# Rotating the expert loop of a hybrid attention and mixture-of-experts layer by two weight units

## The edit

Six edits, all in and around the expert loop.

1. **Rotation.** The units are numbered anew (`UNIT_PLACE`). u0, u1, u4, u5 are the first half of glu and lin, u6 to u9 the second half, u10 and u11 the second product with activation half 0. u2 and u3 (`LATE`) are the second product with activation half 1 of the block before, and stand after u0 and u1 of the next block (`second_half`). The last pair is used after the loop.
2. **Order on ScalarE and VectorE.** `act_high` and `act_low` of half 1, `hidden` of half 1 and the token columns move into the next block, between its first units; `y_out(b-1)` moves from behind u1 to behind u8 on ScalarE, since y is complete only after u3 of block b. A semaphore `row_free` takes the place of ScalarE's wait for the scatter. TensorE's wait before u0 asks for the first half of the token columns only.
3. **Weights** are laid out on the host as `w_units`, 12 units of an expert one behind the other, each a contiguous 1 MB: a source row is 8 KB instead of four runs of 2 KB.
4. **Activation.** `e_sig` = Silu(1.702 * glu) straight from PSUM on ScalarE; VectorE does one min/max of lin (the 1 is in the bias) and one operation min(`e_sig`, constant) * `e_lin`. The 1.702 is divided out in `y_out`. VectorE has two operations a half instead of four.
5. **Second bias** leaves the loop: gate weights by expert (`gate_rows`, two VectorE operations before the loop) are transposed after it (four transposes, one ScalarE copy), multiplied by b_mlp2 (eight float32 matmuls of 32 rows x 512 columns), and VectorE adds eight pieces to X ahead of `add_expert`.
6. The bias preparation before the loop has 2048 columns instead of 3072, with one addition of 1 to half of them.

The core of the diff:

```diff
+UNIT_PLACE = ([(0, g, 0, g * FF) for g in range(2)] + [(1, g, 4, g * 512) for g in range(2)]
+              + [(0, g, 4, g * FF) for g in range(2)]
+              + [(0, g, k, g * FF + 512) for k in (0, 4) for g in range(2)]
+              + [(1, g, 0, g * 512) for g in range(2)])
+LATE = (2, 3)
...
-                sp.dma_start(w_land[u][:, :].rearrange("p (k n) -> p k n", k=4), rows[:, k:k + 4, col:col + 512]).then_inc(ld_u[u], 16)
+                sp.dma_start(w_land[u][:, :], A["w_units"][bass.ds(e, 1), u].rearrange("a p n -> p (a n)")).then_inc(ld_u[u], 16)
...
             def expert_block(b):          # TensorE
+                pe.wait_ge(xgT_set, b * 2 + 1)
+                wait_for(pe, sig_c, b * 2 - 1)
+                wait_for(pe, lin_c, b * 2 - 1)
+                add_bias(b, bank[0:2], 0)
+                first = isinstance(b, int)
+                use_unit(b, 0, xgT_hi, xgT_lo, bank[0:2])
+                use_unit(b, 1, xgT_hi, xgT_lo, bank[0:2], 1 + len(LATE) if first else 1)
+                if not first:
+                    second_half(b)        # waits actT_c, then u2, u3
                 pe.wait_ge(xgT_set, b * 2 + 2)
+                for u in (4, 5):
                     use_unit(b, u, xgT_hi, xgT_lo, bank[0:2])
+                wait_for(pe, sig_c, b * 2)
+                wait_for(pe, lin_c, b * 2)
                 add_bias(b, bank[2:4], 512)
+                for u in (6, 7):
                     use_unit(b, u, xgT_hi, xgT_lo, bank[2:4])
+                turn_act(b, 0)
                 pe.wait_ge(gath, b * 16 + 32)
                 turn_rows(0)
+                for u in (8, 9):
+                    use_unit(b, u, xgT_hi, xgT_lo, bank[2:4])
                 pe.wait_ge(xgT_set, b * 2 + 3)
                 turn_rows(1)
+                pe.wait_ge(actT_c, b * 2 + 1)
+                wait_for(pe, y_set, b * 2)
+                for u in (10, 11):
+                    use_unit(b, u, actT_hi, actT_lo, bank[6:8])
                 turn_act(b, 1)
...
             def y_out(b):                 # ScalarE
-                act.wait_ge(used, (b + 1) * UNITS_BLK)
+                act.wait_ge(used, (b + 1) * UNITS_BLK + LATE[-1] + 1)
+                act.wait_ge(row_free, b + 1)
...
             def expert_block(b):          # ScalarE, b > 0
                     split_unit(b, 0)
+                    token_high(b * 2 + 1, 0)
                     split_unit(b, 1)
+                    split_unit(b, 2)
+                    silu_glu(b - 1, 1)
+                    split_unit(b, 3)
+                    token_high(b * 2 + 2, 1)
+                    split_unit(b, 4)
+                    act_high(b - 1, 1)
+                    split_unit(b, 5)
+                for u in (6, 7, 8):
+                    split_unit(b, u)
+                    y_out(b - 1)
+                split_unit(b, 9)
+                split_unit(b, 10)
+                silu_glu(b, 0)
+                split_unit(b, 11)
                 act_high(b, 0)
...
             def hidden(b, half):          # VectorE
-                nc.vector.tensor_scalar(e_glu[:, :], glu[:, :], LIMIT, None, ALU.min).then_inc(glu_c, 1)
-                nc.vector.tensor_scalar(e_lin[:, :], lin[:, :], LIMIT, -LIMIT, ALU.min, ALU.max).then_inc(hid_read, 1)
-                nc.vector.scalar_tensor_tensor(out=e_lin[:, :], in0=e_lin[:, :], scalar=1.0, in1=e_glu[:, :], op0=ALU.add, op1=ALU.mult).then_inc(lin_c, 1)
-                nc.vector.tensor_tensor(e_act[:, :], e_lin[:, :], e_sig[:, :], ALU.mult).then_inc(act_c, 1)
+                nc.vector.tensor_scalar(e_lin[:, :], bank[2 * half + 1][:, :], LIMIT + 1.0, 1.0 - LIMIT, ALU.min, ALU.max).then_inc(lin_c, 1)
+                nc.vector.scalar_tensor_tensor(out=e_act[:, :], in0=e_sig[:, :], scalar=SILU_TOP, in1=e_lin[:, :], op0=ALU.min, op1=ALU.mult).then_inc(act_c, 1)
...
+            for c in range(C):            # TensorE, after the loop
+                for g in range(2):
+                    nc.tensor.matmul(bank[2 * c + g][:, :], gate_cols[0:E, c * P:(c + 1) * P], b2_rows[0:E, g * 512:(g + 1) * 512],
+                                     start=True, stop=True).then_inc(b2_out, 1)
```

More of the change, by code:

```diff
@@ L526, in every_block, with last_block @@
             return nb
+        def last_block(eng):
+            return eng.value_load(n_blocks[0:1, 1:2], min_val=E - 1, max_val=MAXBLK - 2)
         def bc(ap, m):
@@ L611, in _, with expert_of @@
             sp.wait_ge(tab_ready, 4)
-            def load_units(b):
-                e = sp.value_load(blk_expert[0:1, bass.ds(b, 1)], min_val=0, max_val=E - 1)
-                for u in range(UNITS_BLK):
-                    load_unit(e, b, u)
+            def expert_of(b):
+                return sp.value_load(blk_expert[0:1, bass.ds(b, 1)], min_val=0, max_val=E - 1)
             nb = sp.value_load(n_blocks[0:1, 0:1], min_val=E, max_val=MAXBLK - 1)
             with sp.Fori(1, nb) as b:
-                load_units(b)
-            sp.wait_ge(used, nb * UNITS_BLK)
+                before, e = expert_of(b - 1), expert_of(b)
+                for u in range(UNITS_BLK):
+                    load_unit(before if u in LATE else e, b, u)
+            end = last_block(sp)
+            last = expert_of(end)
+            for u in LATE:
+                load_unit(last, end + 1, u)
+            sp.wait_ge(used, nb * UNITS_BLK + LATE[-1] + 1)
+            sp.dma_start(b2_rows[0:E, :], A["b_mlp2"]).then_inc(ld_b2, 16)
             sp.dma_start(g_fin[:, :], A["g_final"].to_broadcast([P, D])).then_inc(ld_g, 16)
@@ L1756, in _ @@
             for c in range(C):
+                add_second_bias(c)
+            for c in range(C):
                 dve.wait_ge(ld_fin[c], 16)
+                dve.wait_ge(b2_added, 2 * c + 2)
                 add_expert(c, 0)
```

201 lines of the change are left out of this document (107 added, 94 removed).

## The computation

```
...
logits = (hf @ w_router + b_router)
top_val, top_idx = lax.top_k(logits, TOP_K)
wts = jax.nn.softmax(top_val, axis=-1)
...
def expert_block(args):
    xb, e = args                          # up to 128 tokens of one expert
    hid = xb @ w_mlp1[e] + b_mlp1[e]      # 1024 -> 2048
    glu = jnp.minimum(hid[:, :D_FF], SWIGLU_LIMIT)
    lin = jnp.clip(hid[:, D_FF:], -SWIGLU_LIMIT, SWIGLU_LIMIT)
    act = glu * jax.nn.sigmoid(SWIGLU_ALPHA * glu) * (lin + 1.0)
    return act @ w_mlp2[e] + b_mlp2[e]    # 1024 -> 1024
...
```

## Where the time went without the edit

| | |
|---|---|
| median of 3 runs | 2314.77 us (2314.17 to 2316.72) |
| span of the profiled execution | 2312.5 us |
| between that span and the median of the runs | 2.3 us |
| TensorE busy | 2002.8 us, 87% |
| VectorE busy | 1544.4 us, 67% |
| ScalarE busy | 1098.8 us, 48% |
| GpSimd busy | 226.4 us, 10% |
| mean granted TensorE clock | 0.944 |
| DMA, share of 16 engines by the main queue | 58.0% |
| bytes moved | 491.91 MB |

### Its profile

How to read it: one execution, slowest core, us unless ns; L and a number is a source line. 1 busy time by engine, 2 the same in 40 slices (tenths; PEclk the granted TensorE clock), 3 DMA queues, 4 the chain that set the end, 5 groups by cost and what they waited for, 6 DMA issues and landing times.

```text
span 2312.5 us, 25029 instructions
## 1 busy us (share of the span) xinstructions
PE 2002.8 (87%) x8753; PEld 1503.6 (65%) x8753; DVE 1544.4 (67%) x1425; ACT 1098.8 (48%) x1057; POOL 226.4 (10%) x135
## 2 busy tenths in 40 slices
PE   6998799899998886699898998989899898998981
PEld 3454685476666665577677776777777777776771
DVE  1026675652234363688888888888888888888885
ACT  2022323352113323266666666666666666666662
POOL 0000000000000000112121111211112121121210
PEclk9999797799999996699999999999999999999996
DMA  3421000142222243389988898998989999898854
GB/s 127 150 73 37 1 1 1 55 143 76 87 95 73 76 139 146 137 302 335 326 314 314 313 332 315 323 328 315 338 300 322 323 316 330 302 335 322 315 181 194
DMA packets 244241, 491.91 MB, mean 213 GB/s; under 512 B 15154, under 2 KB 15492, under 8 KB 243588
## 3 DMA queue, kind: packets, MB, share of 16 engines
q1 hardware_dynamic: 234836, 474.50, 58.0%
q0 software_dynamic: 9360, 16.80, 2.0%
HBM read 486.27 MB, written 22.28 MB: 220 GB/s over the span
## 4 chain that ended last, share of the span: by engine, by line
PE 64%; DVE 14%; ACT 8%; issue 3%; DMA 2%; ACTq 0%; POOL 0%; SPq 0%; DVEq 0%; POOLq 0%
PE bank L968 14%; PE bank L969 13%; PE bank L970 13%; DVE w_lo L1603 6%; ACT w_hi L1198 5%; PE bank L657 5%; PE bank L681 3%; PE bank L683 3%; PE bank L682 3%; PE bank L666 2%; PE bank L955 2%; PE bank L941 1%; PE bank L650 1%; DVE X L1746 1%; ACT xgT_hi L1220 1%
## 5 line engine op out<-in xcount | busy, mean ns | idle before, releaser
L1603 DVE TENSOR_TENSOR w_lo<-w_land,w_hi 128x2048 fp32r<-128x2048 f32 x384 | 860.3, 2288 | 143.0 <-ACT w_hi L1198 142.9
L1198 ACT ACTIVATE w_hi<-w_land 128x2048 fp32r<-128x2048 f32 x384 | 708.9, 1908 | 13.5 <-DVE blk_expert L1683 13.5
L968 PE MATMUL bank<-w_hi,xgT_hi 128*128 128x512 f32 x1024 | 423.3, 413 | 65.6 <-DVE w_lo L1603 65.6
L969 PE MATMUL bank<-w_hi,xgT_lo 128*128 128x512 f32 x1024 | 404.2, 395 | 0.0
L970 PE MATMUL bank<-w_lo,xgT_hi 128*128 128x512 f32 x1024 | 403.5, 394 | 0.0
L968 PEld LDWEIGHTS bank<-w_hi,xgT_hi 128*128 128x128 f32 x1024 | 195.1, 190 | 124.1 <-DVE w_lo L1603 79.1
L968 PE MATMUL bank<-w_hi,actT_hi 128*128 128x512 f32 x512 | 213.5, 417 | 58.8 <-DVE actT_lo L1710 52.7
L970 PEld LDWEIGHTS bank<-w_lo,xgT_hi 128*128 128x128 f32 x1024 | 195.1, 191 | 42.5
L969 PEld LDWEIGHTS bank<-w_hi,xgT_lo 128*128 128x128 f32 x1024 | 195.7, 191 | 38.8
L970 PE MATMUL bank<-w_lo,actT_hi 128*128 128x512 f32 x512 | 200.6, 392 | 0.0
L969 PE MATMUL bank<-w_hi,actT_lo 128*128 128x512 f32 x512 | 200.1, 391 | 0.0
(11 more groups left out here) (355 smaller groups left out, 2747.1 us busy)
## 6 DMA issues: line engine op xcount, KB each, us to landing
w_land<-in_w_mlp_dram SPq DMA_DIRECT2D x384, 1024.0 KB, 5.7
wslot<-in_w_in_dram SPq DMA_DIRECT2D x11, 2048.0 KB, 7.9
wslot<-in_w_kv_x_dram SPq DMA_DIRECT2D x4, 2048.0 KB, 8.6
yk<-expert_rows SPq DMA_DIRECT2D x4, 2048.0 KB, 14.6
wslot<-in_w_out_dram SPq DMA_DIRECT2D x2, 2048.0 KB, 7.7
wslot<-in_w_q_x_dram SPq DMA_DIRECT2D x2, 2048.0 KB, 7.8
wslot<-in_w_o_x_dram SPq DMA_DIRECT2D x2, 2048.0 KB, 8.0
X<-in_x_dram SPq DMA_DIRECT2D x4, 512.0 KB, 5.7
```

What stands on the lines that cost most here:

```text
L968: nc.tensor.matmul(t[:, :], hi[:, k, :], wh, start=False, stop=False)
L969: nc.tensor.matmul(t[:, :], lo[:, k, :], wh, start=False, stop=False)
L1198: nc.scalar.activation(w_hi[:, u % HI_RING, :], w_land[u][:, :], ACT.Copy).then_inc(hi_set, 1)
L1603: nc.vector.tensor_tensor(w_lo[u][:, :], w_land[u][:, :], w_hi[:, u % HI_RING, :].bitcast(F32), ALU.subtract).then_inc(lo_set, 1)
```

## Forecast, written ahead of the run

Stalls from the order of work bound the kernel before; afterwards the gather cycle would pace 37.0 us blocks. Span 2312.5 - 126.2 (loop) - 0.5 (preparation) + 0.3 (end) = 2186.1, plus 2.3 for the median: 2188 us, range 2142 to 2243.

## Measured

New time over old: 0.9397, so faster.

The changed kernel takes 2175.99 us, the median of four runs (2168.22 to 2176.80); the kernel before took 2314.47 us beside it (2313.37 to 2316.72). The ratio is 0.9397, 95% interval 0.9378 to 0.9416: 138.5 us faster. I had forecast 2188 us and a range of 2142 to 2243.

The account below looks back on a forecast made before the run.

Parts of the forecast that it names:

- the gather is in time: Rival in the loop: gather lands in 5.7 us or the copy is not held up, no stall, 2142 us; chance 0.17.
- Landing and stall: Loop period of 37.0 us, with the gather landing 6.9 us after issue and TensorE standing 1.5 us at turn_rows.
- Start: Before the loop: block 0 begins at 951.7 instead of 953.51; end of u3 in block 1 43.2 us later, at 994.9.
- Last stretch: Behind block 31, without a bias or u0 and u1 but with a 1.6 us wait for actT: 32.7 us.
- Clock: In the loop: half of the 7.4 us lost today to halved clock after stalls is kept, as the stall is shorter.
- End: After the loop: the second bias stays covered by the loads of yk, cost 0.3 us; up to 5.5 if not.
- the 0.5 of the head: Before the loop: the bias preparation, shorter by about a third, gains 0.5 us.
- The bound of 12.7 us for the end: After the loop: b_mlp2 landing, eight matmuls at up to 6.9 us and the last addition: over 12.7 us after y_out at the latest.
- The rival of a later gather: In the loop: gather lands in 8.3 us, or VectorE's order adds a similar wait; 43 us more, 2231; chance 0.22.
- The layout is worth nothing by itself: Weight loads: a block needs 354 GB/s; 2 KB runs give 364 and long runs 429, either enough.
- a later gather beside long runs: In the loop: longer weight packets would lengthen a gather's wait beside them, towards the upper end of 5.7 to 8.3 us.
- The 36.0 us of margin: Weight loads: with the old 2 KB runs at 364 GB/s a block takes 36.0 us, leaving 1 us of margin.

Follow-up runs that it names:

- e1: The changed kernel, with GpSimd issuing the next gather before it waits for y of the block before and scatters it: 2144.20 us, 0.9262 of before.
- e3: The changed kernel with the old weight layout, source rows of 2 KB, four for each partition and unit: 2193.47 us, 0.9492 of before.
- e4: The kernel before with only the weight layout changed, contiguous 1 MB units and 8 KB source rows: 2315.23 us, 1.0007 of before.
- e2: The changed kernel with y_out behind the split of u9 instead of in front of it, on ScalarE: 2321.54 us, 1.0030 of before.
- e8: e1 with the gate rows transposed ahead of block 0 and b_mlp2 loaded during the loop: 2139.81 us, 0.9243 of before.
- e7: The changed kernel with the gather issued ahead of the scatter and source rows of 2 KB: 2137.76 us, 0.9238 of before.
- e12: The kernel before with only the new activation, Silu from PSUM and two VectorE operations a half: 2318.01 us, 1.0011 of before.
- e6: The changed kernel with the old activation, Sigmoid on ScalarE and four VectorE operations a half: 2210.14 us, 0.9533 of before.
- e10: e1 with the old activation, four VectorE operations a half: 2187.13 us, 0.9443 of before.
- e5: The changed kernel with b_mlp2 back in the loop, one more bias pair a block ahead of u10, nothing after the loop: 2189.46 us, 0.9451 of before.
- e11: The changed kernel with 2 KB source rows, the old activation and the second bias in the loop, leaving the rotation: 2210.27 us, 0.9555 of before.
- e9: The changed kernel with a GpSimd memset of an unused 128x1024 piece between the scatter and the copy of cur_in: 2173.65 us, 0.9396 of before.

## Looking back

### Why the prediction was right, point by point

**The mechanism held.** The gather behind the scatter behind y is the cycle that sets the pace: it is the only wait left on TensorE, and e1, in which the gather passes the scatter and nothing else differs, runs at TensorE's own 35.5 us. The rival "the gather is in time" gave 2142 us for a kernel without the wait; e1 took 2144.2.

**The size: 12 us too high.** That is against the medians. Against the spans (2186.1 forecast, 2166.1 measured) it is 20.0, since the profiled execution is 7.8 us shorter than the median. The terms of the 20.0 are:

- *Landing and stall.* The cycle's 37.0 us measured 36.61, with the gather landing in 6.5 us in place of 6.9 and a stall of 0.9 in place of 1.5. Thirty periods: 11.8 us. I had taken the median of before, beside 2 KB runs; e3, with 2 KB runs in the new order, has 7.1 and 37.2 us a block. That 6.9 fitted to 0.4 us was partly luck: no row said what the new order would do to the landing, and its median is 8.3 us with 8 KB runs in the old order (e4) and 8.5 with `y_out` one split later (e2), which would have been a period of 38 us or more.
- *Start.* Block 0 begins 7.8 us before the forecast 951.7. Of the 9.6 us against before, 3.1 stood already at the norm's first operation, which the change does not touch; 1.5 are a shorter landing of the first gather (4.19 for 5.72), 1.6 a shorter copy ahead of it (below), 1.6 the half of the token columns that it need not wait for, and the rest lies in the router and the shorter bias preparation. To the end of u3 in block 1 it then takes 1.5 us more than I summed: together 6.3 us.
- *Last stretch.* 31.9 for 32.7: 0.8 us.
- *Clock.* I had kept 3.7 us on top of the periods. The measured mean of 36.61 holds what there was, one block of 39.28 us (1.6 of it by the clock): 3.7 us less.
- *End.* Forecast +0.3, measured +2.4. The eight float32 matmuls were mis-sized: my 0.43 us was that of one record, and a float32 matmul leaves two, so 16 records are 6.9 us at full clock; they took 12.4, partly at half clock. The load ahead of them landed sooner than forecast (2.3 us for 4.9), which hid part of it: 2.3 + 12.4 + 0.7 = 15.4. The additions cannot run ahead of them, and the cover by `yk` was gone by 2.4 us. The price was small, and e8 shows that it can be had back.

11.8 + 6.3 + 0.8 + 3.7 = 22.6 us less in front of the last `y_out`; with 2.1 more behind it and the 0.5 of the head, which the start holds already, 20.0.

Two sums of mine do not close. The bound of 12.7 us for the end is 4.9 + 6.9 + 0.7 = 12.5, and the upper end of the range, 2231 + 5.5 + 3.7, is 2240 and not 2243. Neither changes the outcome. The rival of a later gather also rested on a wrong reading: the weight loads do not stand in the same queue as the gather; the page of the kernel before has 474.50 MB on q1 and the rows' 16.80 MB on q0.

**"The layout is worth nothing by itself"** was right as it stands (e4) and incomplete: in the new order it is worth 17.5 us (e3), since it shortens the gather's landing there, and nothing again when the gather is in time (e7). My doubt, a later gather beside long runs, came true in the old order, where nothing waits for it (e4), and the opposite came true in the new one (e3). The 36.0 us of margin was no limit.

**The activation** I costed by VectorE's sum and at nothing for TensorE. Alone that is so (e12). In the new order it is worth 34 us (e6), by two mechanisms that I did not have. About 9 us are a floor of 36.9 us under the period, set by `e_act` of half 1, which comes 1.4 us later; with the gather in time the same floor costs 1.4 us a block (e10). Most of the rest are ten late landings, four of them with a lower clock behind.

**The second bias** was worth what its pair costs on the cycle (e5): 13.5 us in the medians, 14.0 by its 0.45 us.

The parts do not add up: taken back one at a time in the new order they are worth 17.5 + 34 + 13.5 = 65 us, and all three together 34 (e11). Two reasons are in the traces. The landing is one term for two of the edits: its mean is 7.1 to 7.2 us in e3, e6 and e11 alike, 6.55 in the changed kernel, so putting both back lengthens it once. And the floor of 36.9 us under e6 is no floor in e11, whose periods are 37.3 us and more by the landing and the bias pair. What is not settled is why the landings of e6 are regular in e11 (6.8 to 7.5 us after the first period) and scattered in e6 (6.2 to 9.5).

### What to carry to other kernels

When a step is moved later, list what stands behind it on its queue: here a scatter that waits for y held a gather that had been free to go, and letting the gather pass is worth another 32 us (2144 in place of 2176). The best versions are e7 and e8, 2138 and 2140 us, 0.924 of before; both edits together were not run.

Price a step by the cycle that it lies on, and then ask for that price again for each other order of the work: layout and activation are worth nothing before the rotation, 17.5 and 34 us after it. And a stall of TensorE costs more than its length as soon as the clock falls behind it.

### What the runs showed of the hardware

- **A stall and the clock.** In the 30 periods between the first `y_out` and the one before the last the granted clock falls to half once in the changed kernel, behind a wait of 1.98 us at `xg`, once each in e3 and e11 (2.61 and 2.53), twice in e5 (4.09 and 4.02), four times in e6 (2.69 to 3.85) and in 26 of 30 periods of e2 (3.2 to 5.3). Each time TensorE's work to the next end of u3 is 1.3 to 2.8 us longer than the 23.5 us it takes otherwise (23.9 in e5 and e11). The length of the wait alone does not tell: e6 has waits of 2.53, 2.62 and 2.67 and e2 four of 3.2 to 3.5 without a fall. Regular waits of 0.9 and 1.4 us (after, e3) and of 0.8 us for `e_act` (e10) leave the clock at 1.00.
- **A one-column copy on GpSimd** lasts until VectorE's low part ends: 2.33 us, with 0.99 us of memset ahead 1.44 (e9), and 1.92 where it starts 0.41 us after the low part (e2). Ahead of block 0 it took 1.76 us in the kernel before and 0.19 in the changed one, in the chain:

```profile
934.83 0.19 POOL cur_in L1852
```

- **The landing of a gather** depends on the order and on the layout of the loads beside it, and not on the layout in one direction. Medians over the loop, 8 KB and 2 KB runs: 6.5 and 7.1 us in the new order (after, e3), 6.9 and 7.1 with the gather first (e1, e7), 8.3 and 7.0 in the old order (e4, before). In e2, where it is issued at another point of the block, 8.5 with 8 KB runs.
- **The rate of the loads.** 368 and 370 GB/s over 200 us of the loop (e1, e7), with 8 KB and 2 KB runs alike. The Trainium skill's limit of about 358 GB/s for a core, which its table has as half of 716, ("DMA: Bandwidth & Descriptors", Specifications) did not bind this kernel, which has one core at work.
